# Column sums of fifteen modulation vectors: blocks turned and added by VectorE, one selection matmul, one accumulator

## The chip, the cores and the metric

The kernel runs on one core of one Trainium2 chip. The time is the device time of one launch in microseconds (us), median of 3 runs. A matmul pass is one record of TensorE; a product of float32 operands takes two passes.

## What is computed

A transformer block of hybrid attention is followed by a two-layer block (differential attention with a feed-forward part, then a short convolution with a feed-forward part), for 512 tokens of width 1024. What matters here is where the shifts, scales and gates come from. A conditioning vector goes through SiLU and is multiplied by a wide matrix:

```python
mod = jax.nn.silu(c) @ w_ada + b_ada
shift, scale, gate = jnp.split(mod, 3, axis=-1)
h = rms_norm(x, norm_gain) * (1 + scale[:, None, :]) + shift[:, None, :]
...
return x + gate[:, None, :] * out
```

The second block has six such parts of 1024 columns for each of its two layers (`ada_w_2`, `ada_b_2`), and two of them are also wanted for a context vector.

## The kernel before, in words

The order of each engine's work is written out by hand, and semaphores join the engines. Activations lie transposed, features on the 128 partitions and tokens along the free axis. The big products are made of three passes a tile (weights and activations are split in a high and a low part, `WH`/`WL` and `A..H`/`A..L`): for a weight panel of 8x128 rows and 128 columns, TensorE does 24 passes of 512 columns (`linear`, `product`). SyncE loads a panel to `WS`, ScalarE rounds it to `WH` in two halves, VectorE makes `WL` = `WS` - `WH` in two halves (`split_panel`, L2016), and `linear` waits for each half (`w_lo`). There are two slots of `WS`, `WH` and `WL`.

Stages that matter here, in order: `z` and `kvq` (projections), `att` (96 attention units `v`; VectorE's loop step `v` adds the bias of unit `v + 2` by `biased`, TensorE's turns unit `v`, makes the logits of later ones and weighs values), `diff` (differential attention, steps `t`), `up0` (22 passes of two panels, gate and up), `down0`, `conv_in`, `conv_out`, `up1`, `down1`. Between them stand norms, at which TensorE waits for a chain over ScalarE and VectorE.

**The modulation parts.** `PARTS` lists 13 of them after the start-up: the gate of the first block (part 0) and the twelve of the second (parts 1 to 12); parts 1 and 2 are also wanted for the context. GpSimd loads each in 8 pieces of 128x1024 to `AW` (L805, 3 slots). VectorE's `add_pieces` multiplies piece `k` with the conditioning value of its row (a per-partition scalar of `CS`) and adds it up in `AA[:, n % 2, :]`, part after part by turns in two accumulators, for the context in `AC`: L2042 or L2048 for the first piece, L2045 or L2051 for the others. So each partition holds a partial sum of 1024 columns, and the 128 partitions have still to be added. TensorE does that with the sums as weights and a column of ones as the moving operand:

```python
for f in range(KT):
    m = mm(bank[:, f:f + 1], sums[:, f * P:(f + 1) * P], ONES[:, 0:1], start=True, stop=True)
```

Eight matmuls of one column for each of 15 sums (13 parts and 2 of the context): `add_part`, `add_context` and `add_beside` (L894 and L911). VectorE takes them out of the bank with the bias of the part added (`take_part` L2061 and L2062, `take_layer_part` L2495) to `M1`, `M2` or `MC`. The start-up sum of shift and scale (L958) is of the same kind and isn't touched.

What sets the places: `Z_PIECES`, `DIFF_PIECES`, `CONV_PIECES` and the loops of `att`, `up0` and `down0` say after which step how many pieces are added; in `up0` it is two pieces at the end of each pass, behind `RAW` (L2728) and `GL` (L2730) and ahead of the next pass's `split` of its second panel. `SMALL_AT` gives the step of `att` at which TensorE makes each small product (`e0`, `e1`: part 1 and its context; `g0`, `g1`: part 2 and its context; `h0`: part 3); `TAKES` gives the four passes of `up0` (5, 9, 13, 17) in which parts 6 to 9 are summed.

Of the kernel before, what the change touches and what calls it, by code (L numbers as in the profile page):

```python
# [41 lines left out]
C_ID, C_BLK, C_ONE, C_ROT, C_MASK, C_HOT, C_HEAD, C_COS, C_SIN = 0, 128, 256, 384, 512, 768, 1408, 1424, 1680  # L42
# [93 lines left out]
DIFF_PIECES = {10: 1, 13: 1, 14: 2, 15: 2, 21: 1, 22: 2, 23: 2, 29: 1, 30: 2, 31: 2}  # L136
# [102 lines left out]
SMALL_AT.update({"e0": 1, "e1": 2, "y0": 11, "y1": 19, "l0": 22, "t0": 25, "y2": 27, "w0": 33, "y3": 35, "g0": 37, "g1": 41, "c0": 54, "c1": 63, "c2": 66, "c3": 86})  # L239
# [34 lines left out]
def sums_before(n):  # L274
    return sum(16 if p[3] else 8 for p in PARTS[:n])

# [43 lines left out]
def hybrid_then_diff_conv(nc, ins, consts, dist_rows, dist_table, out):  # L320
    with ExitStack() as ctx:
# [12 lines left out]
        PAD_B = sb("PAD_B", [P, 40])  # L334
# [21 lines left out]
        DS = sb("DS", [P, 116])  # L356

        IDENT, BLK, ONES, ROT = (CN[:, c:c + P] for c in (C_ID, C_BLK, C_ONE, C_ROT))
# [116 lines left out]
        part_sum, part_read, part_cread = sem("part_sum"), sem("part_read"), sem("part_cread")  # L475
        cs_ready, gains, rows_out, table_in = sem("cs_ready"), sem("gains"), sem("rows_out"), sem("table_in")
# [340 lines left out]
        def _(pe):  # L817
# [72 lines left out]
            def add_up(a, u, sums):  # L890

                bank = take_small(a, u)
                for f in range(KT):
                    m = mm(bank[:, f:f + 1], sums[:, f * P:(f + 1) * P], ONES[:, 0:1], start=True, stop=True)  # L894
                m.then_inc(small_done, 1)
                return m

            def add_part(a, u, n):

                pe.wait_ge(part_sum, sums_before(n + 1))  # L900
                add_up(a, u, AA[:, n % 2, :])

            def add_context(a, u, n):
                pe.wait_ge(part_sum, sums_before(n + 1))
                add_up(a, u, AC[:, :])

            def add_beside(a, u, n, bank):

                pe.wait_ge(part_sum, sums_before(n + 1))
                for f in range(KT):  # L910
                    m = mm(PS[:, bank, f:f + 1], AA[:, n % 2, f * P:(f + 1) * P], ONES[:, 0:1], start=True, stop=True)  # L911
                m.then_inc(small_done, 1)
# [1088 lines left out]
        def _(dve):  # L2001
# [29 lines left out]
            def add_pieces(first, end):  # L2031

                for i in range(first, end):
# [3 lines left out]
                    sums, c = AA[:, n % 2, :], (0 if name == "w_ada" else 8) + k  # L2037
                    step = 2 if with_context else 1
                    dve.wait_ge(part_in[i % A_SLOTS], 16 * (i // A_SLOTS + 1))
                    if k == 0:  # L2040
                        wait(dve, part_read, n - 1)
                        ts(sums, src, CS[:, c:c + 1], None, ALU.mult).then_inc(part_sum, 1)  # L2042
                    else:
                        dve.wait_ge(part_sum, before + step * (k - 1) + 1)
                        stt(sums, src, CS[:, c:c + 1], sums, ALU.mult, ALU.add).then_inc(part_sum, 1)  # L2045
                    if with_context and k == 0:
                        wait(dve, part_cread, n - 1)
                        ts(AC[:, :], src, CS[:, 16:17], None, ALU.mult).then_inc(part_sum, 1)  # L2048
                    elif with_context:
                        dve.wait_ge(part_sum, before + 2 * k)  # L2050
                        stt(AC[:, :], src, CS[:, 16 + k:17 + k], AC[:, :], ALU.mult, ALU.add).then_inc(part_sum, 1)  # L2051

            def take_part(a, u, v, dst, at, read):


                def cut(x, c, n):
                    return x[:, c:c + n] if isinstance(c, int) else x[:, bass.ds(c, n)]
# [3 lines left out]
                tt(cut(dst, at, 4), bank[:, 0:4], cut(VT, v, 4), ALU.add).then_inc(read, 1)  # L2061
                tt(cut(dst, at + 4, 4), bank[:, 4:8], cut(VT, v + 4, 4), ALU.add).then_inc(small_free, 1)  # L2062
# [100 lines left out]
            for j in range(8):  # L2163
# [7 lines left out]
                add_pieces(pieces_by(j), pieces_by(j + 1))  # L2171
            a = At("gate")
# [246 lines left out]
            for v in range(N_ATT):  # L2419
# [58 lines left out]
            def residual(stage, r, gate, squared=True):  # L2478
                for a, more in passes(dve, stage):
# [5 lines left out]
                    if stage == "down0":  # L2485
                        add_pieces(92 + a.i, 93 + a.i)

            def take_layer_part(stage, u, n, bank=None):
# [6 lines left out]
                tt(M2[:, c:c + 8], PS[:, bank, 0:8], VT[:, V_ADAB + c:V_ADAB + c + 8], ALU.add).then_inc(part_read, 1)  # L2495
# [168 lines left out]
            for t in range(2, STEPS):  # L2664
# [52 lines left out]
            def ffn(l, L, part, gain, r, squared):  # L2717
# [3 lines left out]
                for a, more in passes(dve, f"up{l}"):  # L2721
# [25 lines left out]
            for a, _ in passes(dve, "conv_in"):  # L2747
                for j in range(2):
# [29 lines left out]
def constants():  # L2778
# [64 lines left out]
```

## Time and profile before

| | |
|---|---|
| time, median of 3 runs | 1739.77 us (1737.96 to 1743.32) |
| span of the profiled execution, first to last instruction | 1739.3 us |
| mean granted TensorE clock over the span | 0.979 |
| TensorE busy with matmuls | 1672.8 us, 96% |
| TensorE loading weights | 1393.1 us, 80% |
| VectorE busy | 975.8 us, 56% |
| ScalarE busy | 677.8 us, 39% |
| chain that ended last | 88% on TensorE, 6% on VectorE |

The page gives one execution on its own time axis, from the first instruction. Of the three timed runs none is marked as the profiled one; its span stands 0.5 us under their median. Busy times of TensorE overlap: a pass of 512 columns is shown as 0.39 us while the next starts 0.23 us after it, so a share of 96% doesn't say that nothing waits.

### The profile page before, as it was taken

The numbers are of one execution on the slowest core, as the hardware profiler recorded it, in microseconds if no ns is written. First come the engines' busy times: TensorE is split into PE (matmuls) and PEld (weight loads), VectorE is DVE, ScalarE is ACT, GpSimd is POOL, SyncE is SP. The second block draws the span as 40 slices with busy tenths as digits, with TensorE's granted clock in tenths as the row PEclk, the third lists the DMA queues.
The fourth block names the chain that finished last, engine by engine and source line by source line (L and its number), as shares of the span: only waits on it lengthen the run. The fifth ranks groups of instructions, "written<-read, shape, count | busy, mean of one in ns | idle before, by whom it ended". The sixth has DMA issues, their size and how long they took to land.

```text
span 1739.3 us, 22898 instructions
## 1 busy us (share of the span) xinstructions
PE 1672.8 (96%) x8888; PEld 1393.1 (80%) x8888; DVE 975.8 (56%) x1805; ACT 677.8 (39%) x1413; POOL 61.9 (4%) x120
## 2 busy tenths in 40 slices
PE   4999999999999999999999999999999899999999
PEld 2777777777999999777888888887888788888887
DVE  4667466766777766767555554436555533333332
ACT  3334555564455555554322222223222433333221
POOL 0000000000000000000000000000000000000000
PEclk9899998999999999998999999998999999999999
DMA  8886333313223131222666665442443233333332
GB/s 309 210 244 180 99 96 98 97 25 87 54 55 104 38 110 37 86 73 56 189 179 182 192 178 153 116 122 75 130 124 97 73 97 97 97 97 97 100 113 79
DMA packets 290215, 202.02 MB, mean 116 GB/s; under 512 B 76247, under 2 KB 272072, under 8 KB 289082
## 3 DMA queue, kind: packets, MB, share of 16 engines
q1 hardware_dynamic: 266942, 133.21, 27.5%
q0 software_dynamic: 15536, 56.37, 10.7%
q10 hardware_dynamic: 7628, 10.97, 1.9%
q8 instruction: 71, 1.16, 0.3%
q14 instruction: 38, 0.31, 0.1%
HBM read 197.33 MB, written 5.28 MB: 116 GB/s over the span
## 4 chain that ended last, share of the span: by engine, by line
PE 88%; DVE 6%; ACT 2%; issue 2%; DMA 2%; ACTq 1%; SPq 0%; DVEq 0%
PE PS L864 13%; PE PS L866 13%; PE PS L865 13%; PE PS L848 4%; PE PS L846 4%; PE PS L847 4%; PE PS L1285 3%; PE PS L1287 3%; PE PS L1286 3%; PE PS L1335 2%; PE PS L1094 2%; PE PS L1359 2%; PE PS L1068 2%; PE PS L1347 1%; PE PS L1076 1%
## 5 line engine op out<-in xcount | busy, mean ns | idle before, releaser
L2016 DVE TENSOR_TENSOR WL<-WS,WH 128x512 fp32r<-128x512 f32 x416 | 268.0, 686 | 256.2 <-ACT WH L1508 255.7
L1508 ACT ACTIVATE WH<-WS 128x512 fp32r<-128x512 f32 x416 | 237.7, 621 | 179.1 <-PE PS L848 130.7
L864 PE MATMUL PS<-A3H,WL 128*128 128x512 f32 x672 | 262.9, 391 | 0.1
L866 PE MATMUL PS<-A3H,WH 128*128 128x512 f32 x672 | 261.7, 389 | 0.0
L865 PE MATMUL PS<-A3L,WH 128*128 128x512 f32 x672 | 261.4, 389 | 0.0
L864 PEld LDWEIGHTS PS<-A3H,WL 128*128 128x128 f32 x672 | 126.1, 188 | 30.0 <-issue 4.4
L866 PEld LDWEIGHTS PS<-A3H,WH 128*128 128x128 f32 x672 | 126.1, 188 | 26.4
L865 PEld LDWEIGHTS PS<-A3L,WH 128*128 128x128 f32 x672 | 126.2, 188 | 26.0
L846 PE MATMUL PS<-GH,WL 128*128 128x512 f32 x352 | 137.4, 390 | 0.6 <-DVE WL L2016 0.6
L848 PE MATMUL PS<-GH,WH 128*128 128x512 f32 x352 | 137.0, 389 | 0.0
L847 PE MATMUL PS<-GL,WH 128*128 128x512 f32 x352 | 137.0, 389 | 0.0
L2045 DVE SCALAR_TENSOR_TENSOR AA<-AW,CS,AA 128x1024 f32<-128x1024 f32 x91 | 116.4, 1279 | 3.2
L2728 DVE TENSOR_TENSOR RAW<-SQ,PS 128x512 f32<-128x512 f32 x44 | 30.2, 687 | 136.8 <-PE PS L866 129.1
L1976 ACT ACTIVATE GH<-RAW 128x512 fp32r<-128x512 f32 x44 | 27.8, 632 | 194.8 <-DVE RAW L2728 194.8
L805 POOL DMA_DIRECT2D AW<-in_ada_w x96 | 50.8, 529 | 1134.0 <-DVE AA L2045 618.5
L1973 ACT ACTIVATE SQ<-PS 128x512 f32<-128x512 f32 x44 | 26.3, 598 | 137.6 <-PE PS L866 132.3
L846 PEld LDWEIGHTS PS<-GH,WL 128*128 128x128 f32 x352 | 66.1, 188 | 14.7 <-DVE WL L2016 1.0
L847 PEld LDWEIGHTS PS<-GL,WH 128*128 128x128 f32 x352 | 66.1, 188 | 13.7
L848 PEld LDWEIGHTS PS<-GH,WH 128*128 128x128 f32 x352 | 66.1, 188 | 13.6
L1094 PEld LDWEIGHTS PS<-VP,PT 128*128 128x128 f32 x432 | 61.5, 196 | 16.3 <-ACT PT L1705 9.4
L864 PE MATMUL PS<-A4H,WL 128*128 128x512 f32 x176 | 68.6, 390 | 0.0
L865 PE MATMUL PS<-A4L,WH 128*128 128x512 f32 x176 | 68.5, 389 | 0.0
(363 smaller groups left out, 3429.1 us busy)
## 6 DMA issues: line engine op xcount, KB each, us to landing
AW<-in_ada_w POOLq DMA_DIRECT2D x96, 512.0 KB, 4.1
WS<-in_ffn_w_gate_up SPq DMA_DIRECT2D x88, 512.0 KB, 4.6
WS<-in_ffn_w_down SPq DMA_DIRECT2D x32, 512.0 KB, 4.2
WS<-in_sc_w_in SPq DMA_DIRECT2D x24, 512.0 KB, 4.1
AB<-in_w_ada SPq DMA_DIRECT2D x8, 1024.0 KB, 15.7
WS<-in_w_in SPq DMA_DIRECT2D x32, 256.0 KB, 4.4
WS<-in_diff_w_qkv SPq DMA_DIRECT2D x64, 128.0 KB, 2.6
WS<-in_ffn_w_down SPq DMA_DIRECT2D x16, 384.0 KB, 3.5
```

The lines of the kernel that those rows point to most:

```text
L846: mm(out_ap, WL[:, s, k, :], act_hi(k0 + k), start=start and k == ks[0], stop=False)
L847: mm(out_ap, WH[:, s, k, :], act_lo(k0 + k), start=False, stop=False)
L848: m = mm(out_ap, WH[:, s, k, :], act_hi(k0 + k), start=False, stop=stop and k == ks[-1])
L864: mm(PS[:, b, :], wl[:, k, :], hi[:, k, 0:S], start=(k == 0), stop=False)
L865: mm(PS[:, b, :], wh[:, k, :], lo[:, k, 0:S], start=False, stop=False)
L866: m = mm(PS[:, b, :], wh[:, k, :], hi[:, k, 0:S], start=False, stop=(k == KT - 1))
L1094: m = mm(PS[:, OB, c:c + HD], PT[:, v % 2, j * P:(j + 1) * P], VP[:, x, k0 // P + j, HD * g:HD * g + HD], start=(j == 0), stop=(j == n - 1))
L1285: mm(o, th[:, k, tok], wl, start=(k == 0), stop=False)
L1286: mm(o, tl[:, k, tok], wh, start=False, stop=False)
L1508: f(weights(p)[0][:, k, :], WS[:, p % 2, k, :], ACT.Copy).then_inc(w_hi, 1)
L2016: tt(lo[:, k, :], WS[:, p % 2, k, :], hi[:, k, :].bitcast(F32), ALU.subtract).then_inc(w_lo, 1)
L2045: stt(sums, src, CS[:, c:c + 1], sums, ALU.mult, ALU.add).then_inc(part_sum, 1)
```

## The change

The sum over partitions is moved for the most part to VectorE. When a part's 8 pieces are added, `fold` turns each 32x32 block of the 128x1024 sums (rows of a block become columns) and adds up the 32 values of each block along the free axis: 128x1024 becomes 128x32 in `PR` (or `PRC`). Now row `32e' + i` and column `b` hold the sum of column `32b + i` over the 32 rows of quadrant `e'`. One matmul of 32 columns with a selection matrix `SEL` (ones where the two indices agree modulo 32) as weights adds the four quadrants and repeats the result on all four. Column `32b + i` = `128c + 32e + i` is then taken from quadrant `e`, column `b = 4c + e`, by four instructions on 32 partitions each (`spread`), which replace two (`take_part`) or one (`take_layer_part`).

There is one accumulator, `AA[:, 0, :]`, and `AA[:, 1, :]` holds the turned blocks. `fold` is put at step 6 of `z`, steps 2 and 3, 33 and 34, and 67 of `att`, steps 21 and 32 of `diff`, passes 3, 7, 11, 15 and 19 of `up0`, pass 2 of `down0` and the last tile of `conv_in`. `e0` and `e1` move from steps 1 and 2 to 5 and 6. Two pieces of `diff` and those of `down0` come earlier.

```diff
-DIFF_PIECES = {10: 1, 13: 1, 14: 2, 15: 2, 21: 1, 22: 2, 23: 2, 29: 1, 30: 2, 31: 2}
+DIFF_PIECES = {10: 2, 13: 1, 14: 2, 15: 2, 21: 1, 22: 1, 23: 2, 29: 1, 30: 2, 31: 2}
+DIFF_FOLDS = {21: 4, 32: 5}
...
-SMALL_AT.update({"e0": 1, "e1": 2, "y0": 11, "y1": 19, "l0": 22, "t0": 25, "y2": 27, "w0": 33, "y3": 35, "g0": 37, "g1": 41, "c0": 54, "c1": 63, "c2": 66, "c3": 86})
+SMALL_AT.update({"e0": 5, "e1": 6, "y0": 11, "y1": 19, "l0": 22, "t0": 25, "y2": 27, "w0": 33, "y3": 35, "g0": 37, "g1": 41, "c0": 54, "c1": 63, "c2": 66, "c3": 86})
...
+        PR = sb("PR", [P, 2, 32])
...
             def add_part(a, u, n):
 
-                pe.wait_ge(part_sum, sums_before(n + 1))
-                add_up(a, u, AA[:, n % 2, :])
+                pe.wait_ge(part_fold, folds_before(n) + 1)
+                bank = take_small(a, u)
+                mm(bank[:, 0:32], SEL, PR[:, n % 2, :], start=True, stop=True).then_inc(small_done, 1)
...
             def add_beside(a, u, n, bank):
 
-                pe.wait_ge(part_sum, sums_before(n + 1))
-                for f in range(KT):
-                    m = mm(PS[:, bank, f:f + 1], AA[:, n % 2, f * P:(f + 1) * P], ONES[:, 0:1], start=True, stop=True)
-                m.then_inc(small_done, 1)
+                pe.wait_ge(part_fold, folds_before(n) + 1)
+                mm(PS[:, bank, 0:32], SEL, PR[:, n % 2, :], start=True, stop=True).then_inc(small_done, 1)
...
-                    sums, c = AA[:, n % 2, :], (0 if name == "w_ada" else 8) + k
+                    sums, c = AA[:, 0, :], (0 if name == "w_ada" else 8) + k
...
                     if k == 0:
-                        wait(dve, part_read, n - 1)
+                        wait(dve, part_turn, folds_before(n))
...
+            def fold(n, context=False):
+
+                t = folds_before(n) + (1 if context else 0)
+                src, dst = (AC[:, :], PRC[:, 0:32]) if context else (AA[:, 0, :], PR[:, n % 2, :])
+                dve.wait_ge(part_sum, sums_before(n + 1))
+                wait(dve, part_fold, t)
+                dve.transpose(AA[:, 1, :], src).then_inc(part_turn, 1)
+                dve.wait_ge(part_turn, t + 1)
+                if context:
+                    wait(dve, part_cread, n - 1)
+                else:
+                    wait(dve, part_read, n - 1)
+                dve.tensor_reduce(dst, AA[:, 1, :].rearrange("p (b i) -> p b i", i=32), AX.X, ALU.add).then_inc(part_fold, 1)
+
+            def spread(bank, dst, at, v):
+
+                for e in range(4):
+                    rows = slice(32 * e, 32 * e + 32)
+                    m = tt(dst[rows, at:at + 8], bank[rows, 0:32].rearrange("p (c e) -> p c e", e=4)[:, :, e], VT[rows, v:v + 8],
+                           ALU.add)
+                    yield e, m
...
+                if v in (2, 3):
+                    fold(1, v == 3)
...
+                if v in (33, 34):
+                    fold(2, v == 34)
...
+                if v == 67:
+                    fold(3)
...
-                    if stage == "down0":
-                        add_pieces(92 + a.i, 93 + a.i)
+                    if stage == "down0" and a.i < 2:
+                        add_pieces(92 + 2 * a.i, 94 + 2 * a.i)
+                    if stage == "down0" and a.i == 2:
+                        fold(11)
...
                         add_pieces(48 + 2 * a.i, 50 + 2 * a.i)
+                        if a.i % 4 == 3 and a.i < 20:
+                            fold(6 + a.i // 4)
...
+                    if (a.i, j) == (3, 1):
+                        fold(12)
...
+    c[:, C_SEL:C_SEL + P] = np.arange(P)[:, None] % 32 == np.arange(P)[None, :] % 32
```

**VectorE, pass 3 of `up0` into pass 4**, before (`RAW`, `GL`: the product of gate and up and its low part; `AA`: the pieces; `WL`: the next two panels, two halves each):

```order
L2728 TENSOR_TENSOR RAW<-SQ,PS 128x512
L2730 TENSOR_TENSOR GL<-RAW,GH 128x512
L2045 SCALAR_TENSOR_TENSOR AA<-AW,CS,AA 128x1024 x2
L2016 TENSOR_TENSOR WL<-WS,WH 128x512 x4
L2728 TENSOR_TENSOR RAW<-SQ,PS 128x512
```

and with the change:

```order
L2762 TENSOR_TENSOR RAW<-SQ,PS 128x512
L2764 TENSOR_TENSOR GL<-RAW,GH 128x512
L2045 SCALAR_TENSOR_TENSOR AA<-AW,CS,AA 128x1024 x2
L2058 STREAM_TRANSPOSE AA<-AA 128x1024
L2064 TENSOR_REDUCE PR<-AA 128x32
L2016 TENSOR_TENSOR WL<-WS,WH 128x512 x4
L2762 TENSOR_TENSOR RAW<-SQ,PS 128x512
```

The fold stands between the pieces and the first half of the panel that TensorE takes next; it stands so in five passes.

**VectorE, steps 32 to 35 of `att`**, with the change (`ZP<-PS,TBB` is `biased` for units 35, 36 and 37, `QB_T` a normed query, `OC` the compressed branch's output, taken from the side bank):

```order
L2045 SCALAR_TENSOR_TENSOR AA<-AW,CS,AA 128x1024
L2050 SCALAR_TENSOR_TENSOR AC<-AW,CS,AC 128x1024
L2267 MEMSET MARK 1x1
L2274 ISA ZP,SM<-PS,TBB 128x128
L2274 ISA SM 128x1
L2058 STREAM_TRANSPOSE AA<-AA 128x1024
L2064 TENSOR_REDUCE PR<-AA 128x32
L2267 MEMSET MARK 1x1
L2274 ISA ZP,SM<-PS,TBB 128x256
L2274 ISA SM 128x1
...
L2058 STREAM_TRANSPOSE AA<-AC 128x1024
L2064 TENSOR_REDUCE PRC<-AA 128x32
```

Without the change the four lines of the two folds aren't there, and the rest is in the same order.

**VectorE, step 32 of `diff` into step 33**, with the change (`E`: the mixed probabilities, `DS<-PS 128x2`: the maxima of the next unit's two logits):

```order
L2648 SCALAR_TENSOR_TENSOR E<-E,DS 128x768
L2016 TENSOR_TENSOR WL<-WS,WH 128x512 x2
L2058 STREAM_TRANSPOSE AA<-AA 128x1024
L2064 TENSOR_REDUCE PR<-AA 128x32
L2636 TENSOR_REDUCE DS<-PS 128x2
```

Before, the maxima follow `WL` at once.

## Rows read from the trace of the kernel before

**Rows 1.** The page: busy us (share of the span) and instructions, and the clock slices

```profile
PE 1672.8 (96%) x8888; PEld 1393.1 (80%) x8888; DVE 975.8 (56%) x1805; ACT 677.8 (39%) x1413; POOL 61.9 (4%) x120
...
PEclk9899998999999999998999999998999999999999
```

**Rows 2.** Timeline, TensorE: start us, us, engine, line, what, times, idle before

```profile
871.81 1.84 PE L894 MATMUL PS<-CN,AA 128*128 128x1 f32 x16
...
355.07 1.06 PE L1112 MATMUL PS<-KCN,QB_T 128*128 128x64 f32 x8
```

**Rows 3.** Timeline of VectorE and TensorE, passes 3 and 4 of `up0`

```profile
849.96 0.69 DVE L2728 TENSOR_TENSOR RAW<-SQ,PS 128x512 f32<-128x512 f32 x1 [3.28 <-PE PS L866]
...
851.95 2.66 DVE L2045 SCALAR_TENSOR_TENSOR AA<-AW,CS,AA 128x1024 f32<-128x1024 f32 x2
...
854.53 1.28 DVE L2016 TENSOR_TENSOR WL<-WS,WH 128x512 fp32r<-128x512 f32 x2
...
855.36 0.47 PE L864 MATMUL PS<-A3H,WL 128*128 128x512 f32 x1
...
861.12 0.69 DVE L2728 TENSOR_TENSOR RAW<-SQ,PS 128x512 f32<-128x512 f32 x1 [3.28 <-PE PS L866]
```

**Rows 4.** Timeline of VectorE, passes 5 and 6 of `up0`

```profile
872.01 0.69 DVE L2728 TENSOR_TENSOR RAW<-SQ,PS 128x512 f32<-128x512 f32 x1 [3.00 <-PE PS L866]
...
884.72 0.69 DVE L2728 TENSOR_TENSOR RAW<-SQ,PS 128x512 f32<-128x512 f32 x1 [3.00 <-PE PS L866]
```

**Rows 5.** Groups by form, VectorE: count, busy us, mean ns, idle before

```profile
L2045 DVE SCALAR_TENSOR_TENSOR AA<-AW,CS,AA 128x1024 f32<-128x1024 f32 x91 | 116.4, 1279 | 3.2
...
L2559 DVE TENSOR_REDUCE DS<-SQ 128x8 f32<-128x512 f32 x20 | 13.7, 684 | 25.6 <-ACT SQ L1856 25.6
...
L2144 DVE TENSOR_TENSOR ML<-MW,MH 128x1024 fp32r<-128x1024 f32 x8 | 9.8, 1224 | 7.7 <-ACT MH L1598 7.7
L2042 DVE TENSOR_SCALAR AA<-AW,CS 128x1024 f32<-128x1024 f32 x13 | 9.7, 746 | 0.0
```

**Rows 6.** Timelines of VectorE and of TensorE, steps 34 and 35 of `att`

```profile
268.09 0.42 DVE L2252 CUSTOM_DVE_ANT_0 ZP<-PS,TBB 128x256 f32<-128x256 f32 x1
...
269.39 0.75 DVE L2341 TENSOR_TENSOR OC<-PS,SC 128x256 f32<-128x256 f32 x2
...
270.29 0.63 PE L1103 MATMUL PS<-CN,ON 128*128 128x128 f32 x4 [0.21 <-DVE OC L2341]
```

**Rows 7.** Windows: length, busy by engine, then granted clock, DMA share, GB/s

```profile
172.00:192.00 20.00, 19.61 (x102) 14.90 (x100) 7.43 (x31) 9.19 (x26) 0.53 (x1) 0.91 0.42 131
268.00:296.00 28.00, 27.04 (x157) 20.51 (x157) 18.80 (x77) 15.57 (x44) 1.59 (x3) 0.82 0.37 113
333.00:342.00 9.00, 7.02 (x41) 5.12 (x39) 5.75 (x19) 2.71 (x10) 0.40 (x1) 0.81 0.01 4
346.00:356.00 10.00, 10.00 (x63) 8.12 (x62) 6.29 (x26) 5.08 (x14) 0.00 (x0) 0.83 0.22 53
```

**Rows 8.** Timelines of VectorE and of TensorE, steps 32 and 33 of `diff`

```profile
716.33 1.75 DVE L2604 TENSOR_REDUCE DS<-PS 128x2 f32<-128x1536 f32 x1
...
720.04 1.56 PE L1335 MATMUL PS<-KD,QD 64*128 64x256 f32 x8 [1.40 <-ACT E L1890]
```

**Rows 9.** Timeline of VectorE: step 3 of `att`, two norms, the start of `conv_out`

```profile
185.90 0.75 DVE L2105 TENSOR_SCALAR RAW<-PS,GN 128x512 f32<-128x512 f32 x1 [0.95 <-ACT SQ L1533]
...
797.86 0.17 DVE L2495 TENSOR_TENSOR M<-PS,VT 128x8 f32<-128x8 f32 x1 [1.24 <-PE PS L911]
...
1178.35 1.28 DVE L2045 SCALAR_TENSOR_TENSOR AA<-AW,CS,AA 128x1024 f32<-128x1024 f32 x1
...
1321.31 1.29 DVE L2016 TENSOR_TENSOR WL<-WS,WH 128x512 fp32r<-128x512 f32 x2
...
1324.09 0.75 DVE L2474 SCALAR_TENSOR_TENSOR H<-PS,M,H 128x512 f32<-128x512 f32 x1 [1.49 <-PE PS L866]
```

More of the change, by code:

```diff
@@ L275, in sums_before, with folds_before @@
     return sum(16 if p[3] else 8 for p in PARTS[:n])
+def folds_before(n):
+    return sum(2 if p[3] else 1 for p in PARTS[:n])
 def sums_done(i):
@@ L356, in hybrid_then_diff_conv @@
         DS = sb("DS", [P, 116])
-        IDENT, BLK, ONES, ROT = (CN[:, c:c + P] for c in (C_ID, C_BLK, C_ONE, C_ROT))
+        PR = sb("PR", [P, 2, 32])
+        IDENT, BLK, ONES, SEL = (CN[:, c:c + P] for c in (C_ID, C_BLK, C_ONE, C_SEL))
         one = ExitStack()
@@ L888, in turn_in, with add_part @@
                 m.then_inc(tile_done, 1)
[L890 removed]
+            def add_part(a, u, n):
+                pe.wait_ge(part_fold, folds_before(n) + 1)
                 bank = take_small(a, u)
[L893 to L901 removed]
+                mm(bank[:, 0:32], SEL, PR[:, n % 2, :], start=True, stop=True).then_inc(small_done, 1)
             def add_context(a, u, n):
[L904 to L905 removed]
+                pe.wait_ge(part_fold, folds_before(n) + 2)
+                bank = take_small(a, u)
+                mm(bank[:, 0:32], SEL, PRC[:, 0:32], start=True, stop=True).then_inc(small_done, 1)
             def add_beside(a, u, n, bank):
[L909 to L912 removed]
+                pe.wait_ge(part_fold, folds_before(n) + 1)
+                mm(PS[:, bank, 0:32], SEL, PR[:, n % 2, :], start=True, stop=True).then_inc(small_done, 1)
             def square_sum(stage, count, beside=0):
@@ L2051, in add_pieces @@
                         stt(AC[:, :], src, CS[:, 16 + k:17 + k], AC[:, :], ALU.mult, ALU.add).then_inc(part_sum, 1)
+            def fold(n, context=False):
[16 more added lines that the diff above has]
+                    yield e, m
             def take_part(a, u, v, dst, at, read):
-                def cut(x, c, n):
-                    return x[:, c:c + n] if isinstance(c, int) else x[:, bass.ds(c, n)]
                 dve.wait_ge(small_done, a.small(u) + 1)
                 bank = PS[:, SIDE if a.stage == "att" else SMALL, :]
-                tt(cut(dst, at, 4), bank[:, 0:4], cut(VT, v, 4), ALU.add).then_inc(read, 1)
-                tt(cut(dst, at + 4, 4), bank[:, 4:8], cut(VT, v + 4, 4), ALU.add).then_inc(small_free, 1)
+                for e, m in spread(bank, dst, at, v):
+                    if e == 2:
+                        m.then_inc(read, 1)
+                    if e == 3:
+                        m.then_inc(small_free, 1)
             def add_ada():
@@ L2171, in _ @@
                 add_pieces(pieces_by(j), pieces_by(j + 1))
+                if j == 6:
+                    fold(0)
             a = At("gate")
@@ L2494, in take_layer_part @@
                 c = 8 * (n - 1)
-                tt(M2[:, c:c + 8], PS[:, bank, 0:8], VT[:, V_ADAB + c:V_ADAB + c + 8], ALU.add).then_inc(part_read, 1)
+                for e, m in spread(PS[:, bank, :], M2, c, V_ADAB + c):
+                    if e == 3:
+                        m.then_inc(part_read, 1)
                 dve.wait_ge(part_read, n + 1)
@@ L2703, in _ @@
                     piece += DIFF_PIECES[t]
+                if t in DIFF_FOLDS:
+                    fold(DIFF_FOLDS[t])
                 for hd in heads_at(t):
```

8 lines of the change are left out of this document (3 added, 5 removed).

## The prediction

> **What bounds the kernel now.** I read the page first [rows 1]: TensorE is busy 96% of the span at a clock close to full, VectorE 56%. That invites the thought that whatever leaves TensorE comes off the time, and that work put on VectorE is free. An average doesn't answer it; it has to be read at each place that the change touches. So I went on to the timelines around each of the fifteen sums and around each place where a fold will stand, and looked there for what starts the next matmul.
>
> What a sum costs TensorE: 16 passes of one column, 1.84 us as shown, one start each 0.11 us, so some 1.7 us of its time [rows 2]. Fifteen of them: 26 us.
>
> What is to be seen in `up0`: GL is followed by two pieces, then by the low half-panels [rows 3]. The first half of the next panel is begun at 854.53 and ready 0.69 us later, at 855.22; TensorE's first matmul of that panel starts at 855.36, though by its spacing of 0.23 us it was due at 855.20. So at every pass with two full pieces TensorE waits for VectorE already, by 0.16 us. There is no slack there, in spite of VectorE's 56%: its idle time lies elsewhere in the pass (3.28 us ahead of RAW, waiting for TensorE). The pass takes 11.16 us, from 849.96 to 861.12 [rows 3].
>
> **The price of a fold.** A turn of 128x1024 float32 isn't in the trace. Its neighbours of 1024 elements a partition run from 0.746 us (one operand and a scalar) over 1.224 us (two operands) to 1.279 us (three) [rows 5]. I take 1.22, since an instruction over 512 elements costs VectorE the same whether it subtracts or adds up (0.684 us for a TENSOR_REDUCE [rows 5], 0.69 for RAW [rows 3]), which is the rate of the 1.224 us row; for the same reason the reduction over 1024 elements is 1.22 us. Each of the two waits for the instruction before it, and such a pair of pieces takes 2.66 us for two of 1.28 [rows 3], so 0.1 us more for each. A fold is 2 x (1.22 + 0.1) = 2.6 us; with the turn at 0.75 it is 2.2, with it at 1.28 it is 2.7. The Trainium skill (VectorE: DVE Perf Modes, "The three transpose paths") gives 311 ns for a VectorE turn of 128x128 bf16; as an estimate from that page and VectorE's rate here a turn of 1024 columns would be about 1.25 us, and the sum below 0.2 us higher. No run here shows it yet.
>
> The new matmul is two passes of 32 columns. The nearest row has 8 passes of 64 columns in 1.06 us as shown, 0.13 each [rows 2]: 0.25 us. So a sum saves TensorE 1.7 - 0.25 = 1.45 us inside dense work. Four small takes in place of two add some 0.15 us on VectorE.
>
> **The sum, place by place.**
>
> - `up0`, five folds. The fold stands between the pieces and the half-panel for which TensorE waits already. Nothing hides it: 5 x 2.6 = +13.0 us. The delay isn't made up, as RAW of the next pass waits for TensorE again.
> - `up0`, four sums. The pass with a sum takes 12.71 us, from 872.01 to 884.72 [rows 4], against 11.16. Without it the pass falls back to VectorE's 11.16, plus the takes, old and new together some 0.25: -1.3 each, -5.2 us.
> - `att`, part 2 (steps 33 and 34). VectorE works without a pause here, and TensorE waits at 270.29 for the side bank, which OC of 269.39 frees [rows 6]. Both folds stand ahead of OC: +5.2. Later `g0` and `g1` save 2 x 1.65 (by the 1.84 as shown, as they stand among short work): -3.3. Together +1.9 us.
> - `att`, part 1 (steps 2 and 3). `e0` and `e1` go from ahead of step 3 to steps 5 and 6. But what TensorE needs next is RAW, which VectorE makes at 185.90 after an idle 0.95 us [rows 9], and the two folds stand ahead of it and use up all of VectorE's waits there. RAW comes some 0.4 us later than now, and the two small matmuls follow: +0.9 us.
> - `att`, part 3: 1.6 us saved at `h0`, as much lost behind the fold of step 67: 0, between -1.6 and +1.
> - `diff`, step 32. The maxima at 716.33 release ScalarE's exponentials, and TensorE waits 1.40 us for these at 720.04 [rows 8]. The fold is put just ahead of the maxima: +2.6 us. At step 21 the fold falls where VectorE is ahead: 0. The two sums of parts 4 and 5 lie at the norm: VectorE waits 1.24 us for TensorE at 797.86 [rows 9]; that goes, longer takes come: -0.8 us. After it the weight splits ahead of the norm decide, not TensorE.
> - Norm after `down0`: the piece at 1178.35 stands ahead of the weight splits [rows 9] and is moved away, -1.2, takes +0.2: -1.0. In `down0` itself VectorE's fold is covered by panels that are ready some 1.4 us early.
> - `conv_out`: the first half of its second panel is ready at 1322.0, and TensorE needs it when the first tile ends, just ahead of 1324.09 [rows 9]: 1.9 us of cover for 2.6 us, +0.7. At the norm after it the takes add 0.2.
> - `kvq`, part 0: 1.45 us saved, of which VectorE, busy most of that stage, gives back a little: -1.2 us. The fold in `z` is hidden: panels are ready there a tile ahead.
> - One accumulator instead of two: the turn and the next part's first piece are on the same engine, in order. 0.
>
> Subtotal: 13.0 - 5.2 + 1.9 + 0.9 + 0 + 2.6 - 0.8 - 1.0 + 0.7 + 0.2 - 1.2 = +11.1 us.
>
> **The clock.** In `att` the granted clock falls to the lower level (1.2 GHz) shortly after each group of one-column passes: 0.91 over the 20 us around `e0`, `e1`, 0.82 over the 28 us around `g0`, `g1`, 0.83 over the 10 us around `h0`; it falls too where TensorE stood idle without any, at 0.81 over 9 us [rows 7]. A clock of c over T us means 2(1 - c)T at half rate, half of it lost: 1.8, 5.0 and 1.7 us. I expect the stretches after `g1` and `h0` to go, as nothing idle takes their place, and the others to stay, since TensorE then waits for the folds instead: -2.4 us.
>
> Sum: +8.7 us, 1739.8 + 8.7 = **1748.5 us**. It is made on the profiled execution, whose span of 1739.3 is 0.5 under the median of the runs; I set it on the median. A measurement of this kernel can tell about 0.3%, 5.2 us, from no change: below 1734.6 is faster, above 1745.0 slower.
>
> **The rivals.**
>
> - *Cheap turns and a better clock* (0.20). The turn runs at 0.75 us, which takes 0.43 off at each of eight places (-3.5), and all the low stretches of `att` go, -8.2 in place of -2.4. 1748.5 - 3.5 - 5.8 = 1739.2 us: no change. For it: the stretches follow the one-column groups closely. Against it: no sum over 1024 elements runs that fast.
> - *The folds are hidden in `up0`; faster* (0.10). If TensorE's start at 855.36 were set by its own issue and the half-panel only happened to be ready then, a fold would cost nothing as long as the panel is ready 2.6 us ahead of its need; that is the point from which it decides. 1748.5 - 13 - 0.8 = 1734.7 us, and with the clock's gain 1729. Against it: the pass whose first piece is the shorter form takes 10.89 us, from 861.12 to 872.01 [rows 3, 4], so VectorE's length is the pass's.
> - *Everything TensorE sheds comes off* (0.04): 15 x 1.45 and the clock, 1739.8 - 21.8 - 2.4 = 1715.6 us. For it, only the 96%.
> - *The stalls cost the clock as well* (0.16). Each fold stall in `up0` and in `diff` leaves TensorE idle for over 2 us, and one idle stretch of 2 us is followed by a low clock (333 to 342 [rows 7]). Six of them at 1.7 us each: +10.2, 1758.7 us. The Trainium skill (TensorE: Matmul & The Clock Gate, "Why this matters for your kernels") warns of idle gaps between bursts of matmuls by the same mechanism. Against it: the wait of 1.40 us in `diff` [rows 8] isn't followed by a lower clock.
> - That the change doesn't do what it says can be left out: TensorE's order holds 15 matmuls of 32 columns where 120 of one column were.
>
> **How the numbers follow.** The forecast has 0.50. Its own range is 1742 to 1754: the fold at 2.2 or 2.7 (-4, +1), the places in `att` by 3 us either way. Faster: the second and third rival, 0.14, less a little of the second that ends within 0.3%: 0.13. Same: the first rival and the forecast's low edge, 0.20 + 0.07 = 0.27. Slower: 0.60. Range: from 1736, which leaves out the faster cases, to 1759, which takes in the clock rival's middle.
>
> **What would show it.** Right: in `up0` passes 3, 7, 11, 15 and 19 TensorE idle for 2.5 us ahead of its second panel, released by WL, and passes of 13.8 us; passes 5, 9, 13 and 17 of 11.4 us; the logits of `diff` step 33 some 2.6 us later; turn and reduction of 1.2 us each. Wrong: those five passes at 11.2 us, a turn of another size (at 2 us the kernel ends near 1755), or a clock that falls in `up0`.

## The result, and the profile after

The changed kernel takes 1754.33 us (median of 4 runs, 1752.51 to 1756.53) where the kernel before takes 1741.55 (4 runs on the same chip, 1737.96 to 1743.34). The ratio is 1.0076, with a 95% interval of 1.0063 to 1.0088: slower by 13 us, more than the 0.3% that a measurement of this kernel tells from no change. The forecast was slower by 8.7 us, 1748.5.

The page after, TensorE's and VectorE's row and the clock, answers to [rows 1]; the span is 1751.9 us:

```profile
PE 1647.6 (94%) x8678; PEld 1367.0 (78%) x8678; DVE 1019.4 (58%) x1870; ACT 679.1 (39%) x1413; POOL 62.0 (4%) x120
...
PEclk9899999999999999998999999999999899999999
```

TensorE is busy 25.2 us less than before, VectorE 43.6 us more, and the span is 12.6 us longer. So the work did move as the change says, and what TensorE shed was waited for instead.

**The price of a fold.** The two lines of `fold` by source line (durations in ns, least, median and most; first and last start in us):

```profile
L2058 DVE STREAM_TRANSPOSE AA<-AA x13: 1234/1245/1246, 111.9 to 1331.5; 128x1024 f32<-128x1024 f32 x13
...
L2064 DVE TENSOR_REDUCE PR<-AA x13: 1219/1220/1221, 113.2 to 1332.7; 128x32 f32<-128x1024 f32 x13
```

A turn of 1024 float32 columns takes 1.245 us, the sum over them 1.220: both last about as long as the subtraction of two operands in [rows 5], 1.224. The two lines leave out the folds of the context, whose names differ.

**`up0`, a pass with a fold.** The timeline of VectorE and, after the dots, of TensorE, pass 3 into pass 4 (it answers to [rows 3]):

```profile
852.28 0.69 DVE L2762 TENSOR_TENSOR RAW<-SQ,PS 128x512 f32<-128x512 f32 x1 [3.29 <-PE PS L873]
...
854.28 2.67 DVE L2045 SCALAR_TENSOR_TENSOR AA<-AW,CS,AA 128x1024 f32<-128x1024 f32 x2
856.98 1.25 DVE L2058 STREAM_TRANSPOSE AA<-AA 128x1024 f32<-128x1024 f32 x1
858.26 1.22 DVE L2064 TENSOR_REDUCE PR<-AA 128x32 f32<-128x1024 f32 x1
859.40 2.49 DVE L2016 TENSOR_TENSOR WL<-WS,WH 128x512 fp32r<-128x512 f32 x4
865.99 0.69 DVE L2762 TENSOR_TENSOR RAW<-SQ,PS 128x512 f32<-128x512 f32 x1 [4.10 <-PE PS L873]
...
857.30 0.39 PE L873 MATMUL PS<-A3H,WH 128*128 128x512 f32 x1
860.23 0.47 PE L871 MATMUL PS<-A3H,WL 128*128 128x512 f32 x1 [2.54 <-DVE WL L2016]
```

Read it from the end: TensorE's next panel starts at 860.23, released by WL, 2.54 us late. WL begins at 859.40, when the reduction is over. The pass takes 13.71 us, from 852.28 to 865.99, against 11.16 in [rows 3]. Ahead of the next RAW, behind WL, VectorE waits 4.10 us for TensorE: the room was there, a few instructions further down.

**`up0`, a pass with a take.** VectorE, pass 5 into pass 6 (it answers to [rows 4]):

```profile
876.87 0.69 DVE L2762 TENSOR_TENSOR RAW<-SQ,PS 128x512 f32<-128x512 f32 x1 [3.00 <-PE PS L873]
...
878.87 0.70 DVE L2070 TENSOR_TENSOR M<-PS,VT 32x8 f32<-32x8 f32 x4
879.60 2.67 DVE L2045 SCALAR_TENSOR_TENSOR AA<-AW,CS,AA 128x1024 f32<-128x1024 f32 x2
...
888.78 0.69 DVE L2762 TENSOR_TENSOR RAW<-SQ,PS 128x512 f32<-128x512 f32 x1 [3.77 <-PE PS L873]
```

The pass falls from 12.71 us to 11.91, not to 11.4: the four small additions take from 878.87 to 879.60, and all of it stands ahead of WL. TensorE's waits in `up0` together, from the view of waits (us in total, times, longest):

```profile
PE PS L871 <- DVE WL L2016: 14.7, 9, 2.5
```

Nine waits: five of 2.54 us behind the folds, four of 0.5 behind the takes.

**`diff`, step 32 into 33** (timeline of VectorE, ScalarE and TensorE; it answers to [rows 8]):

```profile
714.72 1.24 DVE L2058 STREAM_TRANSPOSE AA<-AA 128x1024 f32<-128x1024 f32 x1
...
717.13 1.75 DVE L2636 TENSOR_REDUCE DS<-PS 128x2 f32<-128x1536 f32 x1
...
718.91 0.90 ACT L1890 ACTIVATE E<-PS,DS 128x768 f32<-128x768 f32 x1 [3.54 <-DVE DS L2636]
...
720.84 1.89 PE L1335 MATMUL PS<-KD,QD 64*128 64x256 f32 x8 [3.81 <-ACT E L1890]
...
723.85 0.78 PE L1373 MATMUL PS<-CAH,WL 128*128 128x512 f32 x1
...
724.43 0.63 PE L1374 MATMUL PS<-CAL,WH 128*128 128x512 f32 x1
```

The fold delays the maxima, the maxima ScalarE's exponentials, these TensorE: it waits 3.81 us where it waited 1.40. Then a pass of 512 columns is shown as 0.63 us in place of 0.39: the clock is at its lower level.

**Where the time went.** ScalarE issues the same 1413 instructions in both kernels, and in the same order but for loads at the start. So the same instruction's start in either trace gives how far the changed kernel is behind at that point, and the differences between such points the price of each place. Beside it stands what of it is a low clock: each us of the span at a granted clock c counts 1 - c, added up from windows of 1 us. That is the most that the low clock can have cost: where TensorE waits anyway it is no time, as some of it in e8 below.

| place | forecast, us | measured | of it the clock |
|---|---|---|---|
| `kvq`, part 0 | -1.2 | -1.5 | 0 |
| `att`, part 1 | +0.9 | +0.6 | 0 |
| `att`, part 2 | +1.9 | -0.4 | -1.7 |
| `att`, part 3 | 0 | -2.2 | -1.7 |
| end of `att`, at 398 us | 0 | +1.6 | +1.7 |
| `diff`, steps 21 and 32 | +2.6 | +4.2 | +1.7 |
| norm ahead of `up0` | -0.8 | 0.0 | 0 |
| `up0` | +7.8 | +9.3 | 0 |
| `down0` | 0 | +0.7 | 0 |
| norm behind it | -1.0 | -1.5 | -1.7 |
| `conv_out` | +0.7 | +0.9 | 0 |
| norm behind it | +0.2 | +1.0 | +1.7 |
| the clock, all of it | -2.4 | in the rows above | 0.0 |
| sum | +8.7 | +12.6 | |

What the 0.7 us of `down0` are stays open. By this count the low clock takes 35.8 us of the span before and 35.8 after, though it stands in other places. Two windows of the changed kernel, the 14 us around step 32 and those of the pass with the fold above (length, busy us of each engine, then granted clock):

```profile
716.00:730.00 14.00, 9.56 (x52) 7.67 (x50) 9.82 (x15) 6.42 (x15) 0.00 (x0) 0.88 0.23 74
...
852.00:866.00 14.00, 11.46 (x51) 9.17 (x50) 8.74 (x11) 3.42 (x6) 1.06 (x2) 1.00 0.66 185
```

### The profile page after: what moved, and what is told of

The parts are those of the page before. It is cut to its first block, busy times and chain, and to the rows that moved or that the text cites. A ratio compares the mean times of both kernels' runs of the same rounds, so it can differ in the third digit from the quotient of the medians.

```text
span 1751.9 us, 22570 instructions
## 1 busy us (share of the span) xinstructions
PE 1647.6 (94%) x8678; PEld 1367.0 (78%) x8678; DVE 1019.4 (58%) x1870; ACT 679.1 (39%) x1413; POOL 62.0 (4%) x120
## 4 chain that ended last, share of the span: by engine, by line
PE 71%; DVE 9%; issue 2%; ACT 2%; DVEq 0%; ACTq 0%
PE PS L871 11%; PE PS L872 11%; PE PS L873 11%; PE PS L853 5%; PE PS L855 4%; PE PS L854 4%; PE PS L1285 3%; PE PS L1287 3%; PE PS L1286 3%; PE PS L1335 2%; PE PS L1359 2%; DVE AA L2045 2%; PE PS L1094 2%; PE PS L1347 1%; DVE WL L2016 1%
## 5 line engine op out<-in xcount | busy, mean ns | idle before, releaser
L2762 DVE TENSOR_TENSOR RAW<-SQ,PS 128x512 f32<-128x512 f32 x44 | 30.3, 688 | 144.8 <-PE PS L873 136.1
L873 PE MATMUL PS<-A4H,WH 128*128 128x512 f32 x176 | 68.5, 389 | 0.0
```

Source lines behind the costliest of these rows:

```text
L873: m = mm(PS[:, b, :], wh[:, k, :], hi[:, k, 0:S], start=False, stop=(k == KT - 1))
```

## The experiments

All ratios are to the kernel before, measured beside the run; 1.0076 is the changed kernel's. The twelve runs stand in the order in which they were made, but for e12, which stands behind e4.

**e1: the folds of `up0` elsewhere in the same pass.**

```diff
                     split(a, 2, more and not a.first())
+                    if l == 0 and a.i and a.i % 4 == 0:
+                        fold(5 + a.i // 4)
                     panel_done(a, 1)
...
                         add_pieces(48 + 2 * a.i, 50 + 2 * a.i)
-                        if a.i % 4 == 3 and a.i < 20:
-                            fold(6 + a.i // 4)
```

> The five folds of up0 are moved from ahead of the low half-panels to behind them, ahead of the next RAW; all else is the changed kernel. Theory (the place costs, not the work): VectorE idles 3.3 us there in a pass without a fold, a fold takes 2.5, so the five waits of 2.54 us of TensorE for WL go and the passes fall back to 11.2 us: -12.7 us against the changed kernel, about +0.5 us against the kernel before (ratio 1.000). Rival 1 (VectorE's work in such a pass is what counts): the fold makes RAW late instead, and the passes stay near 13.7 us, ratio 1.0076. Rival 2 (the turn disturbs the loads or the splits beside it): half comes back, ratio about 1.004.

Measured: 1.0008 (0.9999 to 1.0018). VectorE in the same place:

```profile
857.53 1.28 DVE L2016 TENSOR_TENSOR WL<-WS,WH 128x512 fp32r<-128x512 f32 x2
859.53 1.30 DVE L2016 TENSOR_TENSOR WL<-WS,WH 128x512 fp32r<-128x512 f32 x2 [0.72 <-ACT WH L1508]
860.75 1.24 DVE L2058 STREAM_TRANSPOSE AA<-AA 128x1024 f32<-128x1024 f32 x1
862.01 1.22 DVE L2064 TENSOR_REDUCE PR<-AA 128x32 f32<-128x1024 f32 x1
864.09 0.69 DVE L2764 TENSOR_TENSOR RAW<-SQ,PS 128x512 f32<-128x512 f32 x1 [0.86 <-PE PS L873]
```

The same fold, of the same length, costs nothing: 0.86 us are left of VectorE's wait, and the pass is 11.15 us long (852.94 to 864.09). Not the turn is dear, its place is. Both rivals fall.

**e2: the takes of `up0` moved likewise**, from behind GL to behind the low half-panels of the next pass.

```diff
+                    if l == 0 and a.i - 1 in TAKES:
+                        take_layer_part("ada6", TAKES.index(a.i - 1), 6 + TAKES.index(a.i - 1))
                     panel_done(a, 1)
...
-                        if a.i in TAKES:
-                            take_layer_part("ada6", TAKES.index(a.i), 6 + TAKES.index(a.i))
```

> As the run before, and the four takes of up0 (four small additions each) are moved behind the low half-panels of the next pass too. Theory: the passes with a take, 11.91 us in the changed kernel, are 0.74 us longer than their neighbours because the takes stand ahead of WL; they fall to 11.2 us: another -3.0 us, some 2.5 us below the kernel before, ratio 0.9986. Rival: these passes are as long because of the new matmul and its wait; then no change against the run before.

Measured: 0.9985 (0.9976 to 0.9994), the median 3.5 us below e1's, for a forecast of 3.0. The four passes with a take, 11.87 to 11.91 us in e1's trace, are 11.13 to 11.16 us long, and TensorE's four waits of 0.5 us for WL are gone: the four small additions cost 0.74 us a pass, as the theory has it.

**e3: the second fold of `diff` later.**

```diff
                     if u == UNITS_D:
+                        fold(5)
                         split_panel(P_UP)
...
-                if t in DIFF_FOLDS:
-                    fold(DIFF_FOLDS[t])
+                if t == 21:
+                    fold(4)
```

> The changed kernel, but the second fold of diff stands not in step 32 ahead of the maxima but in the last step, ahead of the split of the norm's first panel, where VectorE idles 3.9 us. Theory: the stall of 2.4 us and the low clock behind it (1.6 us) both go: -4.0 us against the changed kernel, +9.2 against before, ratio 1.0053. Rival (the low stretch has nothing to do with the stall, it turns up elsewhere): -2.4 us, ratio 1.0062; the trace tells by the granted clock over the 14 us behind step 32 and in the rest of diff.

Measured: 1.0063 (1.0046 to 1.0080). That is nearest to the rival's 1.0062, but the theory's 1.0053 lies in the interval too, and so does the changed kernel's 1.0076: the time doesn't decide. The trace shows more (windows around step 32, then in `up0`):

```profile
716.00:730.00 14.00, 10.50 (x68) 8.56 (x66) 10.60 (x19) 7.92 (x19) 0.00 (x0) 1.00 0.22 75
...
858.00:864.00 6.00, 6.00 (x20) 4.74 (x21) 1.55 (x3) 0.00 (x0) 0.00 (x0) 0.72 0.74 218
905.00:911.00 6.00, 3.85 (x11) 3.10 (x12) 3.78 (x6) 1.28 (x3) 0.00 (x0) 0.72 0.75 238
```

The stall of `diff` is gone and the low clock behind it too. But two of the five stalls of `up0`, 2.54 us each as in the changed kernel's trace, now have a low clock beside them (from 859.0 and 906.8 us), where none was, and these two passes are 15.31 and 15.11 us long instead of 13.7. One trace of a kernel doesn't tell whether a given stall brings a low clock. Over the five traces with stalls of 2.54 us at these places it is seven stalls of twenty-five: none of five in the changed kernel and in e6, two in e3, two in e4, three in e12.

**e4: the one-column matmuls back, beside the new one.**

```diff
-                mm(bank[:, 0:32], SEL, PR[:, n % 2, :], start=True, stop=True).then_inc(small_done, 1)
+                mm(bank[:, 0:32], SEL, PR[:, n % 2, :], start=True, stop=True)
+                for f in range(KT):
+                    m = mm(bank[:, 32 + f:33 + f], CN[:, 0:P], ONES[:, 0:1], start=True, stop=True)
+                m.then_inc(small_done, 1)
```

> The changed kernel with eight one-column float32 matmuls (of constants, into unused columns of the same bank) behind each of the fifteen new ones, so TensorE gets back what it shed and VectorE keeps its new work. Theory (a shed matmul comes off only where TensorE was what was waited for): +1.1 us in each of four passes of up0 (13.0 against 11.9), 1.5 in kvq, some 3 at g0 and g1, 1.5 at h0, 1 to 2 at the norms: +12 us, ratio to before about 1.0145. Rival (all of TensorE's time is on the path): 15 x 1.75 = +26 us, ratio 1.0225. Second rival (the one-column matmuls also drop the clock): low stretches of the clock appear behind them in up0 and in att that the changed kernel hasn't, and +5 us more.

Measured: 1.0236 (1.0220 to 1.0251), as the first rival's number, but not by its mechanism. The trace is 29.9 us longer than the changed kernel's; 18.8 of these are the clock (54.6 us lost to it against 35.8), and the other 11.1 are near the theory's +12. In `up0` a pass with such a sum takes 12.92 us, 1.0 more than 11.91. Of the 18.8 us, 13.7 stand in `att`, 1.7 at the norm ahead of `up0` and 3.4 in `up0`, there at two stalls behind folds and not at the groups. In `att` four of the groups stand ahead of long low stretches. TensorE and two windows:

```profile
195.82 1.93 PE L903 MATMUL PS<-CN 128*128 128x1 f32 x16
...
200.82 3.55 PE L912 MATMUL PS<-CN 128*128 128x1 f32 x16
...
198.00:209.00 11.00, 11.00 (x45) 9.21 (x44) 3.30 (x16) 2.78 (x10) 0.00 (x0) 0.53 0.13 37
...
290.00:308.00 18.00, 18.00 (x86) 13.25 (x85) 11.20 (x43) 8.06 (x21) 1.06 (x2) 0.62 0.38 116
```

TensorE isn't idle in these windows: it is busy 11.00 of 11 us and 18.00 of 18, at about half the clock. The second group runs at half speed itself (3.55 us against 1.93). So the second rival holds in `att`, and not in `up0`.

**e12: the same delay in another form** (told here, since it belongs to e4). In place of the eight one-column matmuls, three of 256 columns:

```diff
-                for f in range(KT):
-                    m = mm(bank[:, 32 + f:33 + f], CN[:, 0:P], ONES[:, 0:1], start=True, stop=True)
+                for f in range(3):
+                    m = mm(bank[:, 64:320], CN[:, 0:P], CN[:, 0:256], start=True, stop=True)
```

> The changed kernel with three float32 matmuls of 256 columns (of constants, into unused columns of the same bank) behind each of the fifteen new ones: about the 1.7 us that the eight one-column matmuls of the run e4 took, but in another form. The trace of e4 has 18.8 us more lost to a low clock than the changed kernel's and 11 us more of other time. Theory A (the one-column form brings the low clock): the clock's loss stays near the changed kernel's 36.4 us and only the 11 us are left: some 1765 us, ratio to before 1.014. Theory B (any delay of TensorE there brings it, whatever its form): as e4, 1781 us, ratio 1.023.

Measured: 1.0140 (1.0115 to 1.0165). The same places in its trace:

```profile
195.91 1.54 PE L903 MATMUL PS<-CN 128*128 128x256 f32 x6
...
192.00:203.00 11.00, 10.59 (x59) 8.16 (x58) 4.62 (x20) 5.42 (x15) 0.00 (x0) 0.99 0.18 48
...
284.00:302.00 18.00, 18.00 (x105) 14.05 (x105) 13.50 (x54) 9.33 (x25) 1.06 (x2) 0.90 0.50 145
```

The groups are a little shorter (1.54 us as shown against 1.93, some 6 us over all fifteen), but the low clock costs 37.7 us here against e4's 54.6, and the rest of the difference to the changed kernel is 12.2 us against 11.1. In `att` alone the loss is 8.5 us, as in the changed kernel, against e4's 22.2. It isn't an accident of one trace: the mean granted clock was 0.979 to 0.981 in the four runs of e12 and 0.969 to 0.972 in those of e4. Theory A holds: what brought e4 down was the form of the matmuls among short work, not the delay. What in the form does it (one column a pass, or sixteen passes and weight loads instead of six) isn't told apart.

**e5: no folds.**

```diff
-                dve.transpose(AA[:, 1, :], src).then_inc(part_turn, 1)
+                dve.memset(AA[:, 1, 0:1], 0.0).then_inc(part_turn, 1)
...
-                dve.tensor_reduce(dst, AA[:, 1, :].rearrange("p (b i) -> p b i", i=32), AX.X, ALU.add).then_inc(part_fold, 1)
+                dve.memset(dst, 0.0).then_inc(part_fold, 1)
```

> The changed kernel without its fifteen folds: the turn and the reduction are replaced by a memset of one column and one of 32 (so the sums over the partitions are left out), the new matmuls, the takes and all places stay. It shows what the folds cost in all. Theory (each costs what stands behind it at its place): 12.7 in up0, 5.8 at steps 33 and 34 of att, 2.4 in diff, 0.6 to 1 each at steps 2 and 3, step 67 and in conv_out: -23 us against the changed kernel, some 1731.5 us, ratio to before 0.9945. Rival (the folds of att and diff cost little, as what they delay is late anyway): -14 us, ratio 0.9995. Rival 2 (fifteen times 2.5 us, nothing hidden): -37 us, ratio 0.986.

The sums over the partitions are left out here. Measured: 0.9896 (0.9878 to 0.9913), 1724.29 us. The fifteen folds cost 31 us by the ratios, between the theory's 23 and the second rival's 37. The trace is 30.3 us shorter, and up to 11.6 of these are the clock (24.2 us lost against 35.8); the other 18.7 are 4 us below the theory. Without its folds the change would gain 1.0%: 18 us for what TensorE sheds, with the clock in it.

**e6: the folds of part 2 two steps later** (`if v in (35, 37): fold(2, v == 37)`, and `g0` at step 38).

> The changed kernel with the two folds of part 2 in steps 35 and 37 of att, behind the taking of OC, instead of 33 and 34 ahead of it; g0 goes from step 37 to 38. Theory: TensorE's wait of 5.0 us for OC at L1103 falls to 0.2 us, but VectorE is busy without a pause to 276 us, so that the folds delay ON and the weight split behind them instead; of the 5.0 us some 3 come back as other waits in the trace: -2 us against the changed kernel, ratio to before 1.0065. Rival (what stands behind OC has slack): -5 us, ratio 1.0047. Rival 2 (VectorE's whole work in these steps is the bound, wherever the folds stand): 0, ratio 1.0076.

Measured: 1.0075 (1.0060 to 1.0090): nothing, as rival 2 had it. TensorE's waits from 262 to 300 us, here, and after the dots in the changed kernel:

```profile
PE PS L1076 <- ACT ZP L1696: 3.0, 3, 1.7
PE PS L1094 <- DVE ON L2315: 2.2, 2, 1.9
PE PS L1103 <- DVE OC L2363: 0.2, 1, 0.2
...
PE PS L1103 <- DVE OC L2363: 5.0, 1, 5.0
PE PS L1076 <- ACT ZP L1696: 2.0, 2, 1.0
```

The wait for OC is gone and 5.4 us of other waits stand there in place of 7.3; the low clock from 274 to 288 us takes twice its former loss (6.8 us against 3.4). A wait was moved, not removed: in the changed kernel's trace VectorE is idle nowhere for more than 0.1 us from 262.84 to 274.75, around the two folds, and then for 1.38 us, so two steps on there was room for little of them.

**e7: the edits of e2 and e3 in one.**

> The folds and takes of up0 behind the low half-panels, and the second fold of diff in its last step: two edits together that were run apart. Theory (they are independent): -16 and -2.4 us against the changed kernel, some 1736 us, ratio to before 0.997. Rival (a stall gone in one stage comes back at the norm that follows it): ratio 0.9985 as with the edit in up0 alone.

Measured: 0.9958 (0.9945 to 0.9972), 1735.90 us. They add up, with some 2 us more than forecast, and the kernel is faster than before.

**e8: folds of double length in `up0`** (a second turn and a second reduction in each, between the first turn and the reduction).

> The changed kernel with each of the five folds of up0 made twice over, so that TensorE's waits there are of 5.0 us instead of 2.5. Theory (nothing hides a fold there): +12.5 us for the stalls, ratio to before about 1.0148 if the clock doesn't answer. Rival on the clock (an idle stretch of TensorE of 5 us is always followed by a low clock of 3.4 us, one of 2.5 us only sometimes: two of five in one run, none in another): another 5 x 1.7 us, +21 us, ratio 1.0197, with five low stretches in up0.

Measured: 1.0201 (1.0182 to 1.0220). The first stall and the windows behind the first two:

```profile
863.74 0.76 PE L871 MATMUL PS<-A3H,WL 128*128 128x512 f32 x1 [5.08 <-DVE WL L2016]
...
862.00:871.00 9.00, 7.26 (x20) 5.80 (x21) 3.39 (x5) 0.00 (x0) 0.00 (x0) 0.62 0.42 121
914.00:922.00 8.00, 5.40 (x15) 4.34 (x16) 4.22 (x6) 0.00 (x0) 0.00 (x0) 0.58 0.55 163
```

All five stalls are of 5.08 us, and in all five the clock falls before the stall is over and stays low behind it. The first pass of these takes 18.95 us, 5.24 more than 13.71: 2.54 for the longer stall, 2.7 for the clock. Over all, the trace is 24.9 us longer than the changed kernel's, of which the stalls are 12.7. The loss to the clock is 17.1 us higher (52.9 against 35.8), so that some 5 us of it are no time: they fell where TensorE waited anyway.

**e9, e10, e11: the places in `att` and ahead of `conv_out`**, each on top of the one before, from e7.

```diff
-... "g0": 37, "g1": 41, ...
+... "g0": 46, "g1": 50, ...
...
-SMALL_AT.update({"h0": 70, "lam": 74, "y7": N_ATT})
+SMALL_AT.update({"h0": 82, "lam": 74, "y7": N_ATT})
...
-                if v in (33, 34):
-                    fold(2, v == 34)
-                if 38 <= v <= 66 and v % 4 == 2:
+                if v in (43, 47):
+                    fold(2, v == 47)
+                if 48 <= v <= 76 and v % 4 == 0:
...
-                if v == 67:
+                if v == 79:
                     fold(3)
```

> On top of the run e7: the folds of part 2 go to steps 43 and 47 of att (VectorE idles 1.4 us in step 44, 2.8 in step 48), g0 and g1 to 46 and 50, the eight pieces of part 3 from steps 38 to 66 to steps 48 to 76, its fold to step 79, h0 to 82. Theory (the place costs, also in att): the wait of 5.0 us for OC goes, the two folds cost 1.1 us in step 44: -4 us against e7, and the low clock behind that wait (3.4 us of loss at 268 to 276) goes at least in half: some 1731 us, ratio to before 0.9935. Rival (VectorE is the bound all through steps 33 to 52, as the run with the folds in steps 35 and 37 had it): no gain, ratio 0.9958.

Measured: 0.9953 (0.9938 to 0.9968), 1733.30 us. Nearer to the rival than to the theory; the intervals of e7 and e9 overlap. The wait of 5.0 us for OC is gone from the trace, whose span is 6.2 us shorter than e7's, 3.3 of them the clock, but by the ratios the two are only 0.9 us apart. Whether the place costs anything in these steps stays open.

> On top of e9: the two folds of part 1 go from steps 2 and 3 of att into step 5, ahead of the weight split for which VectorE waits 5.7 us there, e0 and e1 to steps 7 and 9, the first piece of part 2 from step 4 to step 6. Theory: the 0.6 us that part 1 cost the changed kernel (from -1.49 to -0.85) and the saving of e0 and e1, 2.9 us, that the folds ate up: -2 to -3 us against e9, ratio to before 0.992. Rival (RAW of step 3 is late for other reasons, the sums there were beside other work): within 0.7 us of e9.

Measured: 0.9928 (0.9912 to 0.9945), 1729.53 us: -3.8 us against e9's median, measured side by side, and no run of the one overlaps those of the other. The rival's 0.7 us is out. The theory's 2 to 3 us were exceeded by 0.8; the two traces are 1.5 us apart, so the size is less sure than the direction.

> On top of e10: the fold ahead of conv_out (step (3,1) of conv_in) goes behind the second tile of conv_out, where VectorE idles 2.0 us. Theory: the 0.9 us that stand between the traces there go, ratio to before 0.0005 lower than e10. Rival: the fold delays the next tile's residual and the squares by 0.5 us: 0.

Measured: 0.9928 (0.9913 to 0.9942), 1728.71 us: no difference that can be told.

So the change with its work at other places takes 12 to 13 us less than the kernel before, where as it stood it took 13 us more. Between the two lie only places.

## Why the prediction was right, and where it was off

**The forecast and its main term held.** `up0` was the bulk of the sum. A fold was put at 2.6 us and measured 2.54 at TensorE; the passes at 13.8 and measured 13.71; turn and reduction at 1.22 each and measured 1.245 and 1.220. That nothing hides it was read off one gap of 0.16 us in [rows 3], and e1 shows the reading to be the cause: the fold behind WL is free. The Trainium skill (VectorE: DVE Perf Modes, "The three transpose paths") led to an estimate of 1.25 us for the turn, and the trace agrees, at 1.245. With it the rivals of cheap turns, of folds hidden in `up0` and of all savings coming off fall.

**The takes were mis-sized.** The prediction gave old and new takes together 0.25 us and the four passes -1.3 us each. They gave -0.8, from 12.71 to 11.91, as the four additions stand 0.74 us ahead of WL (e2): 2.0 us of the sum. The same error stands in the norm ahead of `up0`: two takes there are eight additions, and the split of its panel starts at 800.36, behind them. After the dots the same place before, where VectorE waited 1.24 us for TensorE in between [rows 9] (`SS`: the sums of squares, `NL`: the panel's low part):

```profile
797.30 1.48 DVE L2025 TENSOR_TENSOR SS<-SS,SQ 128x512 f32<-128x512 f32 x2
...
798.70 0.68 DVE L2070 TENSOR_TENSOR M<-PS,VT 32x8 f32<-32x8 f32 x4
...
799.52 0.69 DVE L2070 TENSOR_TENSOR M<-PS,VT 32x8 f32<-32x8 f32 x4
...
800.36 1.29 DVE L2016 TENSOR_TENSOR NL<-WS,NH 128x512 fp32r<-128x512 f32 x2
...
794.95 1.48 DVE L2025 TENSOR_TENSOR SS<-SS,SQ 128x512 f32<-128x512 f32 x2
...
798.06 0.69 DVE L2016 TENSOR_TENSOR NL<-WS,NH 128x512 fp32r<-128x512 f32 x1
```

From the end of the sums to the split it is 1.58 us now and was 1.63: the additions take up the whole wait, and of the forecast saving of 0.8 us 0.05 is left. The first matmul of `up0` does come 0.6 us nearer, as the matmul over the squares no longer stands behind 32 one-column passes; that is lost again in the first pass, of which 5.3 us stand at the lower clock instead of 4.0. The norm's row is 0.0. A small instruction was costed at its few columns, not at 0.16 us for each.

**The clock term was wrong in kind.** The forecast took 2.4 us off for the low stretches behind `g1` and `h0`, a figure that it doesn't work out from its three windows. They did go, for 3.4 us. But a stretch came at 398 us, behind a wait of 1.08 us that stands in both traces, one behind the fold of `diff` (a stall of 3.81 us), one at the norm behind `conv_out`, and one went at the norm ahead of `conv_in`: 0.0 us in all. The rival that stalls cost the clock as well, given 0.16, was right in `diff`, where it added 1.7 us to a stall forecast at 2.6 and measured at 2.4. In `up0` it was wrong in the profiled run of the change; in other traces two of five stalls of the same length had a low clock beside them (e3, e4), or three (e12), or none (e6). The Trainium skill (TensorE: Matmul & The Clock Gate, "Why this matters for your kernels") warns of idle gaps between bursts. The trace of e8 agrees, with a low clock at five of five gaps of 5.08 us. At the gaps of 2.54 us it was seven of twenty-five. So the zero of the change's trace was partly luck: at 1.7 us for each of seven in twenty-five, five such stalls cost 2.4 us on average (an estimate from these traces).

**The places in `att`.** The wait for OC was 0.21 us before, was forecast to grow by 5.2 us and is 5.03. Part 2 gave +1.3 us beside the clock where +1.9 was forecast, part 1 +0.6 where it was +0.9. Part 3 saved 0.5 us beside the clock, within its bounds. At steps 33 and 34, e6 shows that one has to look further than the next wait: the place two steps on was as bad.

**The sum.** +8.7 forecast, +12.6 in the trace, +13 in the medians. Over the forecast stand the takes with 2.8 us and the clock with 2.4. The norm behind `down0` gave nothing beside the clock (+0.2 where -1.0 was forecast: TensorE comes there earlier and waits 2.1 us for the squares instead of 0.6), `down0` cost 0.7. Against these stand several terms that came out 0.3 to 0.9 us better than forecast, in `kvq`, `att`, the folds of `up0` and the norm behind `conv_out`. The misses are some 7 us one way and some 3 us the other, and leave the 3.9 us between forecast and trace: that the total came this near is in part luck, that it is slower by the folds of `up0` is not. The time lies in the range (1736 to 1759).

## What to carry to other kernels

An engine that is busy 56% has room on the average only. Before work is put on it, look at each place for what the next engine waits for and where the engine itself idles in the same loop; here a few instructions further down were worth 2.5 us each, and the places alone turned +0.8% into -0.7%. Count small instructions one by one, at their own duration in the trace. And hold the clock as a term of its own that is added up over the whole span: a low stretch gone at one place may stand at another.

## What the runs showed of the hardware that was not expected

Groups of sixteen one-column float32 passes among the short matmuls of `att` brought the granted clock to 0.53 over 11 us and 0.62 over 18 us though TensorE was never idle there (e4); as many groups of six passes of 256 columns, nearly as long, left it at 0.99 and 0.90 (e12). Between wide matmuls, in `up0`, the kernel before has four such groups and no low stretch from 808 to 1179 us. The loss to the clock over the span was 32.6 to 41.0 us in the runs without them (leaving out the doubled folds, 52.9, and the run without folds, 24.2), and it differs between traces of the same instructions: e3 and the changed kernel are alike up to step 32 of `diff`, and at the end of `att`, at 405 us, e3's trace is 2.0 us behind, with 3.4 us more lost to the clock.
